# Pooling matrices in the memory of the key weights, earlier issue of odd-layer weights and of one block's squares, four buffers for stored keys and values

### What does this kernel compute?

```python
for l in range(DEPTH):
    h = modulate(y, norm1_g[l], shift, scale)       # RMS norm over 1024 channels, then scale and shift
    if l % 2 == 0:   # short conv beside (neighbourhood) attention; P's keys and values are outputs
        a, q, k, v = even_proj(h, even_w_in[i], ...)   # q, k RMS-normed per head
        new_na_k.append(kp); new_na_v.append(vp)
        mix = concatenate([a, attention(q, k, v)]) @ even_w_out[i]
    else:            # pooling beside latent attention
        p, q, ckv, kpe = odd_proj(h, ...)    # q = norm(q_lat) @ w_q_b
        k, v = mla_kv(ckv, kpe, w_kv_b[i])   # keys and values expanded from the latents (S: cached ones first)
        p = pool_mixer(u, pool_w, pool_scale)  # window means minus the token, a map per group
        mix = concatenate([p, attention(q, k, v)]) @ odd_w_out[i]
    y = y + g1 * mix
    y = y + g2 * (relu(modulate(y, norm2_g[l], ...) @ mlp_w1[l]) ** 2 @ mlp_w2[l])
```

### Which lines change?

Six edits. The ring `stage` gets four slots instead of two; the two new ones lie on the convolution's buffers `cg` and `ub`, and the first copy of P's convolution therefore waits for the key copies and for the stores of keys and values. In odd layers `wv` and `ck` move ahead of `wq`. In group S `PA` and `pw` move onto the start of the region, where the key weights `wk`, the value weights and the latents `ck` were, and `u` moves 1536 columns behind it; their loads are wanted 5 us before the first `u` instead of 3 us behind it, and wait for the expansion of keys and values instead of the end of all their users. The loads of odd-layer weights for group S are wanted 20 us (`wq`: 10 us) before the keys' expansion instead of 9 us (2 us), and wait for the attention before and the exponentials of the layer below, no longer for the MLP of the layer below. Last, the base time from which the norm of S's second block at layer 0 is planned goes from 65 to 56.

```diff
@@ -727,7 +727,7 @@
             m.Pr = slots(lo, 3 if S else 2, (128, 1024), BF16)
             m.rPr = ring("Pr%s%d" % (n, l), 3 if S else 2)
             if not S:
-                m.stage, m.rstage = slots(lo, 2, (128, 512)), ring("stage%d" % l, 2)
+                m.stage, m.rstage = slots(lo - 2 * G.n, 4, (128, 512)), ring("stage%d" % l, 4)
             lo += 512 * (3 if S else 2)
             if S:
                 m.stg, m.rstg = slots(lo, 2, (128, 480)), ring("stg%d" % l, 2)
@@ -753,10 +753,10 @@
             if S:
                 m.wk = view(lo, (128, 2, 512), BF16)
                 lo += 512
-            m.wq = view(lo, (128, 3, 768), BF16)
-            m.wv = view(lo + 1152, (128, 2, 512), BF16)
+            m.wv = view(lo, (128, 2, 512), BF16)
+            m.ck = view(lo + 512, (128, 2, 512), BF16)
+            m.wq = view(lo + 1024, (128, 3, 768), BF16)
             lo += 1664
-            m.ck = view(lo, (128, 2, 512), BF16)
             m.ql = view(lo + 512, (128, 3, 512), BF16)
             m.qt, m.rqt = slots(lo + 1280, 2, (128, 8, 96), BF16), ring("qt%s%d" % (n, l), 2)
             m.kp, m.rkp = slots(lo + 2048, 2, (128, 192), BF16), ring("kp%s%d" % (n, l), 2)
@@ -768,10 +768,11 @@
                 m.TQ = view(lo + 256, (128, 2, 8, 32))
                 lo += 768
             assert lo <= SZ
-            m.u = view(z1, (128, G.nt, 512), BF16)
+            m.u = view(z1 + 1536 if S else z1, (128, G.nt, 512), BF16)
             lo = z1 + G.nt * 256
-            m.PA = view(lo, (128, 20, 128), BF16)
-            m.pw = view(lo + 1280, (128, 4, 128), BF16)
+            p0 = z1 if S else lo
+            m.PA = view(p0, (128, 20, 128), BF16)
+            m.pw = view(p0 + 1280, (128, 4, 128), BF16)
             k = 3 if S else 4
             m.Pr, m.rPr = slots(lo + 1536, k, (128, 1024 if S else 512), BF16), ring("Pr%s%d" % (n, l), k)
             m.rk = rkS
@@ -787,7 +788,7 @@
 
         NPOOL = ("S", 0, 1, 1)
         squares_ring = lambda N: rSQp if N == NPOOL else (rSQf if N[1:3] == (0, 1) else rSQn)
-        X0 = {0: 10.0, 1: 46.0, 2: 65.0}
+        X0 = {0: 10.0, 1: 46.0, 2: 56.0}
         H0 = 38.0
         LAG = dict(nsq=3.2, sum=2.3, shift=1.0, qks=2.9, qkr=3.6, qkn=5.0, av=2.6, ls=2.9, lr=3.6, ln=5.2, ks=1.9, kr=3.4, kt=3.0,
                    qt=6.0, qr=2.4, qn=3.4, pm=2.0, tab=5.0)
@@ -825,6 +826,12 @@
             if G is GS:
                 return [("mf", "S", l - 1, 1, 7), ("opv", l, 7, 1)]
             return [("mf", "P", l - 1, 0, 7), ("esv", l - 1, 3, 1, 7)]
+
+        def free_loads(G, l):
+            return [("opv", l, 7, 1), ("esv", l - 1, 3, 1, 7)] if G is GS else free_odd(G, l)
+
+        def free_PA(G, l):
+            return [("kn", "S", l, kb, 3) for kb in range(3)] + [("kv", "S", l, kb, 3 if kb else 1) for kb in range(3)] if G is GS else free_u(G, l)
 
         def free_u(G, l):
             last = 2 if G is GS else 0
@@ -1512,6 +1519,8 @@
                     sl = slice(k * 512, (k + 1) * 512)
                     o, x = m.cg[:, sl], psum("cx", g, l, j, k, 0)
                     need = [("aT", g, l, k, j - 1)] if j else free_conv(G, l)
+                    if j == 0 and G is GP:
+                        need = need + [(x, l, n) for x in ("qkc", "nakst", "navst") for n in range(4)]
                     for w in after("act", ("cx", g, l, j, k, 0), *need):
                         act.wait_ge(*w)
                     act.activation(out=rows(o) if G is GS else o, in_=grid(x) if G is GS else x, func=AF.Copy).then_inc(
@@ -2207,20 +2216,20 @@
             def odd_loads(G, l):
                 g, m, i = G.name, AM[G.name, l], l // 2
                 t = T["kn", "S", l, 0, 0] if G is GS else T["lk", g, l, 0, 0]
-                yield t - 9.0
-                for w in after("pool", *free_odd(G, l)):
+                yield t - (20.0 if G is GS else 9.0)
+                for w in after("pool", *free_loads(G, l)):
                     pool.wait_ge(*w)
                 if G is GS:
                     pool.dma_start(out=m.ck[:, :, 0:256], in_=ckvT[i].rearrange("p (k c) -> p k c", k=2)).then_inc(*landed("cached latents loaded", "ckc", l, mb=0.25))
                 pool.dma_start(out=m.wk, in_=wkb[i].rearrange("p (k c) -> p k c", k=2)).then_inc(*landed("key weights loaded", "wk", g, l, mb=0.5))
                 pool.dma_start(out=m.wv, in_=wvb[i].rearrange("p (k c) -> p k c", k=2)).then_inc(*landed("value weights loaded", "wv", g, l, mb=0.5))
-                yield t - 2.0
+                yield t - (10.0 if G is GS else 2.0)
                 pool.dma_start(out=m.wq, in_=wqb[i].rearrange("p (k c) -> p k c", k=3)).then_inc(*landed("query weights loaded", "wq", g, l, mb=1.1))
 
             def pool_loads(G, l):
                 g, m, i = G.name, AM[G.name, l], l // 2
-                yield T["u", g, l, 0] + 3.0
-                for w in after("pool", *free_u(G, l), *free_odd(G, l)):
+                yield T["u", g, l, 0] + (-5.0 if G is GS else 3.0)
+                for w in after("pool", *free_PA(G, l), *free_odd(G, l)):
                     pool.wait_ge(*w)
                 pool.dma_start(out=m.PA.rearrange("p a t -> p (a t)"), in_=PAd).then_inc(*landed("pool windows loaded", "PA", g, l))
                 pool.dma_start(out=m.pw.rearrange("p a t -> p (a t)"), in_=poolw[i]).then_inc(*landed("pool maps loaded", "pw", g, l))
@@ -2339,8 +2348,8 @@
 
             def odd_loads(l):
                 m, i = AM["S", l], l // 2
-                yield T["kn", "S", l, 0, 0] - 9.0
-                for w in after("sp", *free_odd(GS, l)):
+                yield T["kn", "S", l, 0, 0] - 20.0
+                for w in after("sp", *free_loads(GS, l)):
                     sp.wait_ge(*w)
                 sp.dma_start(out=m.kraw[:, 0:2, :], in_=kpec[i].rearrange("p (c d) -> p c d", c=2)).then_inc(*landed("cached rotary keys loaded", "krc", l))
                 sp.dma_start(out=m.cs.rearrange("p a t d -> p (a t d)"), in_=CSd).then_inc(*landed("rotation tables loaded", "cs", l))
```

### What does the profiler show before the change?

The page is one execution under the profiler, slowest core; times in us unless marked ns, Lnnn a source line. Parts: engine busy times, 40 slices in busy tenths (PEclk is TensorE's granted clock), DMA queues, the critical chain, the costliest instruction groups (busy, mean ns, idle before and its releaser), DMA issues.

```text
span 2385.5 us, 38824 instructions; the slowest of 8 cores (2369.6 to 2385.5 us)
## 1 busy us (share of the span) xinstructions
PE 2270.3 (95%) x13050; PEld 1090.7 (46%) x13050; DVE 1198.7 (50%) x1960; ACT 1138.3 (48%) x1829; POOL 391.9 (16%) x695
## 2 busy tenths in 40 slices
PE   3898899999999999999999999999999999999999
PEld 1453344455444534454444543444554454444444
DVE  3545655554457522554446546565544763245443
ACT  2655653432536488452144646544342657863110
POOL 2310111211114300121011210122110331001000
PEclk9999999999999999999999999999999999999999
DMA  9766568976654535688575756669685536336444
GB/s 192 167 104 111 99 115 137 175 130 112 121 97 78 104 53 97 117 155 159 101 124 87 132 98 123 115 106 158 106 140 88 90 65 120 64 52 133 75 75 115
DMA packets 89166, 267.73 MB, mean 112 GB/s; under 512 B 18192, under 2 KB 23696, under 8 KB 88976
## 3 DMA queue, kind: packets, MB, share of 16 engines
q0 software_dynamic: 76544, 245.17, 60.5%
q1 hardware_dynamic: 12432, 20.09, 2.6%
HBM read 492.41 MB, written 11.67 MB: 211 GB/s over the span
## 4 chain that ended last, share of the span: by engine, by line
PE 84%; DMA 7%; issue 3%; ACT 2%; DVE 2%; POOL 1%; ACTq 0%; DVEq 0%; POOLq 0%; SPq 0%
PE psall L879 84%; DMA arena<-ada_w 1%; DMA WC<-even_w_out 1%; DMA WC<-mlp_w 1%; DMA arena<-PA 1%; DMA arena<-rpbx 1%; DMA WC<-ada_w 1%; ACT RS L1476 1%; PE psall L1246 0%; ACT arena L1567 0%; DVE arena L1945 0%; DVE arena L1848 0%; ACT arena L1465 0%; DMA WC<-odd_w_in 0%; DMA nak_out<-arena 0%
## 5 line engine op out<-in xcount | busy, mean ns | idle before, releaser
L879 PE MATMUL psall<-arena 128*128 128x512 bf16 (+9 forms) x3960 | 802.7, 349 | 31.3 <-DMA arena<-PA 5.0
L879 PE MATMUL psall<-hT,WC 128*128 128x512 bf16 x2608 | 618.4, 383 | 19.6 <-ACT hT L1450 4.5
L1834 DVE SCALAR_TENSOR_TENSOR yT<-psall,mod,yT 128x512 f32<-128x512 f32 x480 | 359.2, 749 | 389.1 <-PE psall L879 386.7
L879 PEld LDWEIGHTS psall<-arena 128*128 128x128 bf16 (+2 forms) x3960 | 346.1, 97 | 448.1 <-issue 97.8
L879 PE MATMUL psall<-hT,arena 128*128 128x512 bf16 x2072 | 476.5, 379 | 0.2 <-ACT hT L1703 0.2
L1848 DVE SCALAR_TENSOR_TENSOR arena<-psall,arena 128x512 bf16<-128x512 f32 x384 | 264.3, 690 | 370.5 <-ACT arena L1465 368.3
L1465 ACT ACTIVATE arena<-psall 128x512 bf16<-128x512 f32 x384 | 229.0, 597 | 418.3 <-PE psall L879 414.7
L879 PEld LDWEIGHTS psall<-hT,WC 128*128 128x128 bf16 x2608 | 250.2, 98 | 319.4 <-issue 39.9
L879 PE MATMUL psall<-arena,WC 128*128 128x512 bf16 x1408 | 339.7, 383 | 11.6 <-DMA WC<-even_w_out 7.0
L879 PEld LDWEIGHTS psall<-hT,arena 128*128 128x128 bf16 x2072 | 199.9, 98 | 228.3 <-issue 1.6
L1427 ACT ACTIVATE SQn<-yT 128x512 bf16<-128x512 f32 x168 | 105.1, 627 | 227.1 <-DVE yT L1834 146.9
(11 more groups left out here) (128 smaller groups left out, 1365.2 us busy)
## 6 DMA issues: line engine op xcount, KB each, us to landing
WC<-mlp_w POOLq DMA_DIRECT2D x128, 512.0 KB, 6.7
arena<-mlp_w POOLq DMA_DIRECT2D x128, 512.0 KB, 6.3
WC<-ada_w POOLq DMA_DIRECT2D x76, 512.0 KB, 8.3
WC<-even_w_in POOLq DMA_DIRECT2D x36, 512.0 KB, 8.8
arena<-ada_w POOLq DMA_DIRECT2D x20, 512.0 KB, 13.5
WC<-even_w_out POOLq DMA_DIRECT2D x16, 512.0 KB, 8.0
WC<-odd_w_in POOLq DMA_DIRECT2D x16, 512.0 KB, 8.7
WC<-odd_w_out POOLq DMA_DIRECT2D x16, 512.0 KB, 8.4
```

The costliest lines, as they stand in the source:

```text
L879: return pe.matmul(out, lhsT=lhsT, rhs=rhs, start=first, stop=last, skip_group_check=shared)
L1834: dve.scalar_tensor_tensor(out=yT[:, n, blk(tb)], in0=x, scalar=mod[:, l, gate + n, G.m:G.m + 1], in1=yT[:, n, blk(tb)], op0=ALU.mult, op1 ...
```

### How fast was the old version?

| | |
|---|---|
| time, median of 3 (lowest to highest) | 2401.32 us (2401.27 to 2402.6) |
| the profiled execution: time, span | 2387.06 us, 2385.5 us |
| TensorE matmuls (PE), busy | 2270.3 us, 95% of the span |
| VectorE (DVE), ScalarE (ACT), GpSimd (POOL), busy | 1198.7, 1138.3, 391.9 us |
| chain that ended last | PE 84%, DMA 7%, issue 3%, ACT 2%, DVE 2%, POOL 1% |
| DMA queue of GpSimd | 245.17 MB, 60.5% of 16 engines' span |

### What was expected?

The prediction took TensorE, busy for 95% of the span, as the bound, so only shorter idle time counts. It summed 6 us at the start and 5 us in the odd layers to 11 off 2401.3, about 2390 us, range 2380 to 2402.

### Did it help?

New time over old: 0.9895, so faster.

With the change the kernel took 2372.29 and 2371.68 us; the ratio to the kernel before is 0.9895, with a 95% interval of 0.9856 to 0.9934. In many later executions of the kernel before, 21 of 33, a pair of cores shows a mean granted clock of 0.98 instead of 0.99 and the time is some 14 us longer (2397.6 to 2406.2 us, against 2388.5 to 2389.8 us), so times are compared at equal clock here, between executions without such a pair. The profiled execution of before took 2387.06 us, that of after 2372.29 us, 14.8 us less (median span of the eight cores: 2378.6 and 2365.9 us). The forecast of 2390 us and the range of 2380 to 2402 us lie above that.

What follows compares the result with a forecast made beforehand.

Steps and rivals of the forecast that it cites:

- The base: Time of the kernel before, 2401.3 us, from which the prediction took off its 11 us.
- the sum: Total gain counted: 6 us at the start plus 5 us in the odd layers, 11 us.
- The start: TensorE's 7.67 us idle until 80.27 us plus slow matmuls behind it, 9.4 us together; 6 us counted as gain.
- The new wait of the first convolution copy: At P's first convolution copy: the added wait should find its stores long done; no cost counted.
- The earlier weights: Odd layers: two TensorE waits for key weights, 3.6 us, should go nearly whole; part of 5 us counted from 8.6.
- The pooling matrices: Odd layers: two TensorE waits for them, 5.0 us, should go nearly whole; part of 5 us counted from 8.6.
- The risk: Planner's new order pushes norms or MLP weights back; TensorE waits 20 us more, about 2410 us; slower by over 0.2%: 0.13.

### Why the prediction came out too small

**The direction was right, the size was not.** It forecast 11 us off 2401.3 us, 2390 us; the kernel took 2372.29 and 2371.68 us. Executions of equal clock (a mean granted clock of 0.99 on every core) differ by 14.8 us (2387.06 and 2372.29 us).

**The base is the term that failed most.** The waits were read from a profiled execution of 2387.06 us, but subtracted from 2401.3 us, the median of three timed executions of 2401.3 to 2402.6 us; a fourth took 2387.18 us. From 2387.06 us the same 11 us give 2376 us, 4 us from the measured time. Of the 18 us by which the forecast missed, 14.2 us are the base and 3.8 us the sum.

**The start was sized well, by a gap that hardly closed.** The prediction held that TensorE's idle 7.67 us ahead of the second block's norm sums, and the slow matmuls behind it, would shrink by 6 us. TensorE is still idle for 6.84 us there (core 1; 6.7 to 7.2 us on the eight cores). The last square starts 6.0 us earlier, and so it is the second block's first projection, some 25 us later, that no longer waits (2.06 us) nor runs at half clock: 4.0 us in the stretch from 104 to 117 us, in every kernel that had the new base time and in none without it; 5.3 us in all at the start. That 5.3 is near 6 is luck: the time came from another wait than the one that was counted. At the start the base time needs the four slots: with it alone the start lost 6.0 us (+6.4, -4.0, +3.6), since a store of keys of 8.74 us still held one of two slots. What the slots do alone was not run. The new wait of the first convolution copy held nothing up, as the prediction had it: ScalarE's copies start at 130.5 and 138.4 us (core 1), and what it waited for there is VectorE and TensorE, no store.

The gap stayed because a store still stands in it: a store of values held one of the four slots, VectorE's copy of values waited for it, and the second pair of squares, whose sum TensorE waited for, came behind that copy. In the same stretch squares and norm ran against each other: VectorE's scaling of the first block's norm, which takes two inputs from SBUF, took 2.31 us for one instruction where the typical one takes 0.74, while GpSimd squared and then scaled. VectorE's timeline, then GpSimd's (core 1):

```profile
72.64 2.31 DVE L1825 SCALAR_TENSOR_TENSOR NT<-yT,A,RT 128x512 f32<-128x512 f32 x1
...
77.91 0.69 DVE L1926 COPY arena<-psall 128x512 f32<-128x512 f32 x1 [0.88 <-DMA nav_out<-arena]
78.52 0.42 DVE L1806 TENSOR_TENSOR SQn<-SQn 128x512 bf16<-128x512 bf16 x1
```

```profile
71.70 2.05 POOL L2143 TENSOR_TENSOR SQn<-yT 128x512 bf16<-128x512 f32 x2
73.72 0.69 POOL L2156 TENSOR_SCALAR hT<-NT,mod 128x512 bf16<-128x512 f32 x1
```

The Trainium skill, on the page "SBUF — State Buffer", section "Who interferes with whom", says that a VectorE instruction with two SBUF inputs contends with a GpSimd instruction that reads SBUF; these rows agree, with 1.57 us (2.31 - 0.74) more in one instruction. VectorE afterwards still waited 0.88 us for the store, so this did not set the end of the gap.

**The earlier weights were sized a little small.** The prediction counted the wait for the odd layers' key weights, 3.6 us. Issued sooner, these loads took away the waits for key weights (3.6), value weights (1.5) and one for a projection weight (1.2 on the slowest core) behind them. With the earlier issue alone, the two stretches before the odd layers' keys gain 1.7 and 4.0 us, with the whole change the same 5.7 us, and kernels without the earlier issue gain at most 0.9 us there.

**The pooling matrices are the step whose mechanism failed.** The prediction held that TensorE's two waits for them, 5.0 us, and the 3.6 us for key weights would "go nearly whole", and counted 5 of these 8.6 us for the odd layers. The waits for the pooling matrices went on every core, but the time did not follow them. Behind the second odd layer's keys nothing was gained: where TensorE waited 0.3 to 2.5 us for the matrices, it now waits 1.2 to 2.9 us for a projection weight, and the stretch is 1.3 us longer. In the first, pooling and attention take 5.9 us less; with the whole change except for the pooling edit the wait is back (1.7 to 3.0 us on the eight cores), and they still take 5.1 us less than before. With the start's edits alone they take 12.9 us less, and on five of eight cores the wait is gone although the load was not edited. A kernel with none of the change, whose planner was only told 0.64 instead of 0.63 us for a ScalarE instruction, takes 7.9 us less there. So the kernel before had an unfavourable order in this stretch: TensorE waited 2.51 us for the matrices and then four more times at the first heads (1.00, 0.65, 0.59 and 0.93 us), and ran at half clock. All seven other orders are shorter there, by 3.6 to 12.9 us.

What the pooling edit is worth in all depends on the order that it meets: taken out of the whole change it costs 4.3 us (2376.3 against 2372.0 us, means at equal clock, not timed side by side); added to the earlier weights alone, with the new places of weights and latents, it gains 8.1 us (2373.6 against 2381.7 us, timed side by side). Counting 5 us for the odd layers was too little either way: their edits alone took 15.3 us off.

**The risk was seen, with the other sign.** The prediction feared that the planner's new order would cost 20 us. New orders made single stretches up to 8.5 us shorter and others up to 6.4 us longer. In the whole change 5.9 us gained at the pooling stand beside 3.8 us lost elsewhere.

**The main cause.** Of the 13.1 us on the median core, 5.7 us are the odd layers' weights, issued sooner, and 5.3 us the start, where squares issued sooner and two more slots let the second block's norm come 6 us earlier. Each appears at the same size in a kernel that has only that part. The other 2 us are the balance of the planner's order. But the totals of the parts do not add up: at equal clock the odd layers' edits alone took 15.3 us off, the start's alone 10.0 us, and all together 15.1 us (each between means). Each part alone gains 12 to 13 us at the first odd layer's pooling and attention, where both together gain 5.9 us; beside the odd layers' edits, the start's edits add nothing that shows in the total. Why one order of that attention suits better than another was followed no further than to these waits, and stays open.

### What carries over to other kernels?

Where a planner orders a program, no edit is a local one: time a neutral nudge first, cut the traces where equal work is done, and credit an edit only with a step that every kernel with it shows and none without it. Set the totals of the parts beside that of the whole: where they do not add up, as here, the order has moved too. A wait that is listed for one load is not yet a gain: see what stands next behind it, and count the smaller waits behind the same issue as well. Subtract rows from the time of the execution in which they were read.

### What was not expected of the hardware?

The granted clock fell to half behind waits of which none was longer than 1.00 us. Before, TensorE waited 1.00, 0.65, 0.59 and 0.93 us between 834.8 and 841.1 us, and then ran at half of its 2.4 GHz for 3 us without being idle. Ahead of that, a single wait of 2.51 us, which ended at 822.01 us, was followed by 10 us at full clock. The windows of these stretches (us, busy us and instructions of PE, PEld, DVE, ACT and POOL, granted clock, DMA share, GB/s):

```profile
822.00:832.00 10.00, 9.99 (x120) 6.34 (x121) 6.05 (x9) 5.05 (x9) 0.53 (x1) 1.00 1.01 191
836.00:841.00 5.00, 2.92 (x12) 0.83 (x10) 0.69 (x1) 2.77 (x4) 0.53 (x1) 1.00 0.60 98
841.90:845.10 3.20, 3.20 (x10) 1.08 (x8) 0.00 (x0) 1.23 (x3) 0.00 (x0) 0.50 0.11 22
846.00:849.00 3.00, 3.00 (x15) 1.35 (x14) 0.75 (x1) 2.31 (x4) 0.00 (x0) 1.00 0.00 0
```

After (core 1), waits of 1.09 and 0.31 us at the first heads were followed by the half clock as well:

```profile
827.20:830.40 3.20, 3.17 (x9) 0.96 (x8) 1.35 (x2) 0.97 (x2) 0.00 (x0) 0.50 0.46 91
```

So here a string of short waits cost more than its sum: before, the four waits are 3.17 us, and behind them 8 matmuls took 2.63 us (at 843.77 us) where 8 like them took 1.90 us (at 847.10 us). And a reorder that removes nothing moved single stretches by up to 4.5 us, while its total stayed within 0.3%.
